# Order of the last two expert groups, and refills in halves for one more group, in a two-layer mixer + MoE kernel

**Profiler page.** How to read it: one execution, slowest core, us unless ns; L and a number is a source line. 1 busy time by engine, 2 the same in 40 slices (tenths; PEclk the granted TensorE clock), 3 DMA queues, 4 the chain that set the end, 5 groups by cost and what they waited for, 6 DMA issues and landing times.

```text
span 729.4 us, 9561 instructions
## 1 busy us (share of the span) xinstructions
PE 688.4 (94%) x3394; PEld 338.0 (46%) x3394; DVE 312.0 (43%) x825; ACT 164.5 (23%) x401; POOL 68.7 (9%) x94
## 2 busy tenths in 40 slices
PE   6999999899999999995999999989999999999966
PEld 3476444635444424342345855545544444234512
DVE  2278653554533412222253866445544333122303
ACT  2014433222111201121221144241211221121202
POOL 1046112000000000000011551310000000000000
PEclk9999999999999999998999998999999999999979
DMA  9990574188999999999799209632979999999992
GB/s 348 435 395 1 227 309 172 68 359 330 394 425 425 429 425 426 425 423 425 317 424 432 112 0 400 266 110 90 423 319 403 428 422 425 423 426 423 427 422 97
DMA packets 25041, 241.22 MB, mean 331 GB/s; under 512 B 2784, under 2 KB 3168, under 8 KB 4768
## 3 DMA queue, kind: packets, MB, share of 16 engines
q1 hardware_dynamic: 24992, 240.58, 79.7%
HBM read 239.52 MB, written 1.05 MB: 330 GB/s over the span
## 4 chain that ended last, share of the span: by engine, by line
PE 82%; DMA 11%; DVE 3%; SPq 1%; issue 1%; ACT 1%; DVEq 0%
PE bank L755 25%; PE bank L784 11%; DMA ring<-experts 10%; PE bank L532 8%; PE bank L631 8%; PE bank L727 7%; PE bank L544 6%; PE bank L796 5%; PE bank L558 4%; PE bank L769 1%; PE bank L614 1%; PE bank L745 1%; DMA x<-x_in 1%; PE bank L600 1%; PE bank L585 1%
## 5 line engine op out<-in xcount | busy, mean ns | idle before, releaser
L755 PE MATMUL bank<-ring,tokens 128*64 128x512 f32 (+1 forms) x704 | 191.7, 610 | 0.0
L1372 DVE TENSOR_SCALAR slot_home<-bank 128x256 fp32r<-128x256 f32 x26 | 11.0, 425 | 201.2 <-PE bank L771 201.2
L784 PE MATMUL bank<-ring,act_turned 128*64 128x512 f32 (+1 forms) x352 | 95.9, 598 | 0.9 <-ACT act_turned L1663 0.9
L755 PE MATMUL bank<-slot,tokens 128*64 128x512 f32 (+1 forms) x192 | 92.8, 625 | 0.0
L755 PEld LDWEIGHTS bank<-ring,tokens 128*64 128x64 f32 (+1 forms) x704 | 52.5, 128 | 72.1 <-issue 72.1
L755 PE MATMUL bank<-gate_up_slot,tokens 128*64 128x512 f32 (+1 forms) x160 | 75.3, 626 | 0.0
L1663 ACT COPY act_turned<-bank 128x256 f32<-128x256 f32 x26 | 9.7, 372 | 276.1 <-PE bank L771 276.1
L727 PE MATMUL bank<-selection,token_parts 128*128 128x256 f32 x448 | 68.5, 300 | 3.6 <-DVE selection L1243 3.6
L727 PEld LDWEIGHTS bank<-selection,token_parts 128*128 128x128 f32 x448 | 59.2, 198 | 21.9 <-issue 21.7
L631 PE MATMUL bank<-area,hT 128*128 128x512 f32 x128 | 61.6, 620 | 0.2
L532 PE MATMUL bank<-ring,hT 128*128 128x512 f32 x128 | 56.9, 602 | 0.3
(11 more groups left out here) (279 smaller groups left out, 839.8 us busy)
## 6 DMA issues: line engine op xcount, KB each, us to landing
ring<-experts SPq DMA_DIRECT2D x38, 2048.0 KB, 20.7
ring<-experts SPq DMA_DIRECT2D x56, 1024.0 KB, 19.6
gate_up_slot<-experts SPq DMA_DIRECT2D x10, 2048.0 KB, 22.5
slot<-experts SPq DMA_DIRECT2D x10, 2048.0 KB, 12.9
ring<-w_in SPq DMA_DIRECT2D x16, 1152.0 KB, 16.2
slot<-experts SPq DMA_DIRECT2D x16, 1024.0 KB, 12.2
hT<-experts SPq DMA_DIRECT2D x10, 1024.0 KB, 21.4
area<-w_out SPq DMA_DIRECT2D x2, 4096.0 KB, 29.7
```

Of the source, the lines that this page charges most:

```text
L755: mm = pe.matmul(bank[0][c:c + w, :], xT[:, p.par, k, p.off + c:p.off + c + w], up_w[slot_of(j)][:, k * 2 * FF:(k + 1) * 2 * FF], start=False,
L784: mm = pe.matmul(bank[1 + h][c:c + w, :], ag[:, k, c:c + w], down_w[slot_of(j)][:, k * D + h * 512:k * D + h * 512 + 512], start=(k == 0), ...
L1372: dve.tensor_scalar(home[:, :], bank[2][:, 0:SEQ], 0.0, None, ALU.is_gt).then_inc(home_ok.sem, 1)
```

**Starting point.**

| what | value |
|---|---|
| time, median of 3 | 730.35 us |
| profiled execution, its own time | 731.17 us |
| span of the profiled execution | 729.4 us |
| TensorE busy | 688.4 us (94%) |
| VectorE / ScalarE busy | 312.0 us (43%) / 164.5 us (23%) |
| DMA | 241.22 MB, mean 331 GB/s |
| chain that ended last, by engine | PE 82%, DMA 11%, DVE 3% |

**Task.**

```python
for l in range(DEPTH):                       # DEPTH = 2
    proj = rms_norm(x, norm1_g[l]) @ w_in[l]             # 1024 -> 2304
    mix  = [pool, RG-LRU, dilated attention] of proj, each normalised
    x = x + mix @ w_out[l]
    h = rms_norm(x, norm2_g[l])
    top_val, top_idx = top_k(h @ router_w + router_b, 4); gates = softmax(top_val)
    for each expert e and the tokens that chose it:
        gu   = h @ w_gate_up[e] + b_gate_up[e]           # 1024 -> 512
        gate = minimum(gu[:, :256], 7); up = clip(gu[:, 256:], -7, 7)
        y    = ((up + 1) * gate * sigmoid(1.702 * gate)) @ w_down[e] + b_down[e]   # 256 -> 1024
    x = x + sum over a token's four experts of gate * y
```

**Change tried.** The queue's program has one new branch at group 10: the down weights of places 27 and 28 are asked for ahead of the gate/up weights of places 29 to 32, behind the wait for group 9's down product. Group 2's refills (places 10 and 11) are asked for in halves. On TensorE, group 0's combine moves from the first turns to behind group 2's gate/up product. Group 11 is turned, taken down and combined ahead of group 12's gate/up product; VectorE and ScalarE follow the same order.

```diff
 def up_pieces(j):
-    return 2 if RING <= j < RING + 4 else 1
+    return 2 if RING <= j < RING + 6 else 1
...
                 for g in range(GROUPS):
                     free_up = [j for j in range(RING, N) if group_of[j - RING].n == g]
                     free_down = [j for j in range(RING, N) if group_of[j - RING].n == g - 1]
+                    if g == GROUPS - 3:
+                        sp_.wait_ge(*dn_ps.at(l, 2 * g))
+                        for j in free_down:
+                            load_down(j)
+                        free_down = []
...
-                        if p.n < 2 and k == KD // 2 - 1:
+                        if p.n < 3 and k == KD // 2 - 1:
                             mm.then_inc(gu_half.sem, 1)
...
                 def group_turn(p, before):
                     gate_up(p)
+                    if p.n == 2:
+                        combine(group[0])
                     turn(before)
...
                     gather(1, 1, 0)
                     down(group[0])
                     gather(1, 1, 1)
-                    combine(group[0])
                     gather(1, 1, 2)
                     gather(1, 1, 3, b=1)
...
-                group_turn(group[GROUPS - 1], group[GROUPS - 2])      # TensorE
-                turn(group[GROUPS - 1])
-                down(group[GROUPS - 1])
-                combine(group[GROUPS - 1])
+                for p in group[GROUPS - 2:]:
+                    if p.n == GROUPS - 1:
+                        gate_up(p)
+                    turn(p)
+                    down(p)
+                    combine(p)
...
-                group_turn(group[GROUPS - 1], group[GROUPS - 2])      # VectorE
-                homes(group[GROUPS - 1])
-                down_rest(group[GROUPS - 1])
+                for p in group[GROUPS - 2:]:
+                    if p.n == GROUPS - 1:
+                        swiglu(p, False)
+                    homes(p)
+                    down_rest(p)
...
-                group_turn(group[GROUPS - 1], group[GROUPS - 2])      # ScalarE
-                turned_out(group[GROUPS - 1])
-                down_out(group[GROUPS - 1])
+                for p in group[GROUPS - 2:]:
+                    if p.n == GROUPS - 1:
+                        tanh(p)
+                    turned_out(p)
+                    down_out(p)
```

More of the change, by code:

```diff
@@ L321, in build @@
         xT_dve, xT_act = counter("xT_by_dve", 2 * BATCHES), counter("xT_by_act", 2 * BATCHES)
-        gu_half = counter("gate_up_half_product", 2)
+        gu_half = counter("gate_up_half_product", 3)
         gu_ps, gu_rd = counter("gate_up_product", GROUPS), counter("gate_up_read", GROUPS, base=1)
```

**Estimate beforehand.** Each layer was taken to end on weights. Per layer -5.2 + 5.0 - 1.3 + 1.4 gave about -0.1, so -0.2 for both: 730.1 us, range 725.5 to 734.0.

**Outcome.** Run time stayed within half a per cent, up by 0.33%.

| | before | after |
|---|---|---|
| median, 20 runs each | 729.52 us (724.97 to 732.19) | 732.12 us (726.96 to 735.18) |
| ratio, 95% interval | 1 | 1.0033 [1.0018, 1.0048] |
| profiled execution: its own time / its span | 731.17 / 729.4 us | 732.75 / 731.0 us |

The kernel became slower by a third of a per cent, a small loss, but its interval lies clear of 1. The forecast was 730.1 us, a hair faster: the measured time lies inside the stated range of 725.5 to 734.0, and the sign of the forecast was wrong.

A forecast was written before the change was run, and what follows sets the result against it.

The forecast's parts named there:

- Group 11 finished inside the wait: End of each layer: only SwiGLU and turning left between group 12's two products, 3.3 us instead of 8.5, 5.2 less.
- Weights of group 12 landing 5.0 us later: End of each layer: 2 MB of down weights go ahead of 8 MB, delaying the last landing by 5.0 us.
- The moved combine: Between groups 1 and 3: only about 0.5 of 1.84 us won back, group 3 and its refills 1.4 us later per layer.
- Halves of group 2: Group 2's refills: halves fill an empty queue stretch, but it runs dry again ahead of group 3's refills; counted as nothing.
- The clock: Group 12's gate/up product: with about 4 us idle, clock falls half the time, 1.3 us gained per layer.

**Why the prediction was wrong.**

The forecast was 0.2 us faster than before; measured were 2.6 us slower. Main cause of the measured outcome: group 0's combine, moved behind group 2's gate/up product. It used to run while TensorE would have waited for VectorE's copy of gathered tokens. Moved, it leaves a wait of 1.2 us and comes on top later, so group 3's product, and with it the refills that feed the rest of the layer, start 1.54 us later in each layer, in every trace that has the move. With it alone put back the kernel took 730.27 us (0.9999 [0.9977, 1.0020]), against 732.12 us (1.0033 [1.0018, 1.0048]) for the whole change. The clearest evidence has TensorE's clock held at 2.4 GHz around group 12, by small products with unused results in its waits: so held, the whole change took 726.81 us (0.9962 [0.9945, 0.9978]), and the new end of the layer alone, without the move and the halves of group 2, 723.78 (0.9927 [0.9912, 0.9943]). The move and the halves (group 2's refills asked for in halves) together cost 3.0 us (2.6 by the ratios), and 2 x 1.54 is 3.1.

The forecast was a sum of five terms per layer. Point by point:

- **Group 11 finished inside the wait, 5.2 us less between group 12's two products.** Right: at a held clock the time from the start of its gate/up product to its down product went from 15.44 us to 10.36, 5.1 less.
- **Weights of group 12 landing 5.0 us later, behind 2 MB more.** Right in kind, a little too large: at a held clock its product starts 4.2 us later, counted from group 3's product. The loads did stay back to back at 410 to 430 GB/s. The Trainium skill, "DMA: Bandwidth & Descriptors", section "Bandwidth", puts the ceiling on the SBUF side at 435 GB/s, and these rows agree, as they lie just under it.
- **The moved combine, 1.4 us later.** Right: 1.54. Of the 1.84 us that the combine took, 0.37 was won back ahead of group 2's product (the forecast had 0.5), and the time from there to group 3's product grew by 1.91.
- **Halves of group 2, nothing.** Right for the queue, whose empty stretch only moved from about 532 to 549 to 552 us. At a held clock the combine's 3.1 us cover the whole 3.0 and leave nothing for them to cost, and from group 3's product to group 12's it is 162.5 and 162.8 us with them, 162.5 and 162.5 without. Without the clock held, the kernel with the new end alone took 732.54 us, and 730.27 with the halves added, while the mean granted clock went from 0.977 to 0.979. That this gain is all clock was not shown.
- **The clock, 1.3 us gained per layer.** This is the step that failed: "With about 4 us of idleness I expect the fall half the time". TensorE waited about 3 us for the weights instead of 7.45 and 6.31, and the clock still fell to 1.2 GHz in both layers; the product took 8.74 us, not 7.05. Before, it took 8.92 and 9.64 us, so the two layers together gained 1.1 us and not 2.6. And the term looked at one wait only. The new order exposes the SwiGLU of group 12, a second wait of 2.25 us with the turning behind it, and in the second layer the clock fell again there: the last down product took 4.78 us instead of 3.69, which is the 1.1 us again. Over many runs, holding the clock was worth 4.7 us to the kernel before (729.48 to 724.82), 5.3 us to the changed one (732.12 to 726.81) and 8.8 us to the kernel with only the new end (732.54 to 723.78). So the clock credit of 2.6 us was not there. By these medians it was a debit of 0.6, which their scatter does not tell from nothing.

Put together: with the clock left out, the terms of the prediction gave 2 x (-5.2 + 5.0 + 1.4) = +2.4 us, and the whole change against the kernel before, both with the clock held, measured +2.0 (1.7 by their ratios). That the sum came so near is in part luck: the same terms as measured give 2 x (-5.1 + 4.2 + 1.54) = +1.3. Adding -2.6 for the clock made the forecast -0.2. The +2.0 and the debit of 0.6 make up the measured +2.6 (732.12 - 729.52), as they must, since both come from the same medians. The wrong term was large enough to hide a loss that the other terms had found.

The Trainium skill, "TensorE: Matmul & The Clock Gate", Part 1, says that "the default state is throttled, and activity releases the throttle." The traces agree: the fall comes around the waits, it is over once the products have run for some microseconds (0.50 at 708 to 710 us, 0.95 at 710 to 712), and small products in the waits removed it. The prediction treated the lower clock as a penalty of one long wait, where it should have been asked of each wait that the new order leaves or opens.

What stays open: why the moved combine alone cost only 0.5 us (729.97 us, 1.0010 [0.9995, 1.0026]) with its shift of 1.54 us per layer in the trace. Its mean granted clock was higher, 0.982 against 0.979, which fits, but it was not run with the clock held. Without the clock held the parts do not add up: the move alone cost 0.5 us, the new end alone 3.1 us (732.54 us, 1.0039 [1.0020, 1.0057]), and the whole change 2.6. So how much each adds at the clock as granted is not settled. Nor was the change run with the old order of the loads.

**What to carry to other kernels.**

Before moving a piece of work off a spot, ask what it covers there: a combine of 1.84 us between two gathers was covering a 1.2 us wait, so it cost 0.4 us where it stood and 1.9 us elsewhere. Where a stage ends on weights and TensorE waits there, first hold its clock with throwaway products in the wait (4.7 us here, more than any reordering gave), and compare reorderings only then: without that, the new end of the layer read +3 us, and with it -1. When a sum of terms that rows show comes out on one side and a single term with a guessed chance turns it, forecast the side of the rows.

**What the runs showed of the hardware.**

- One kernel's executions spread by as much as 8 us (726.97 to 735.35), and the time followed the mean granted clock of each. In the twelve executions of the kernel with the new end alone the clock ran from 0.986 down to 0.972; in the six of the same kernel with small products in the waits it was 0.989 to 0.993, and the times lay within 2.2 us. One profile shows one draw of this: of those twelve the quickest was the one profiled, and its trace does not show what the median did.
- The clock fell around waits much shorter than the 7.45 and 6.31 us of the kernel before. Three kernels with the new end and no small products left six traced layers: it fell around all six waits for the weights (2.67 to 3.34 us), and around two of the six waits for VectorE (2.25 us, with the turning behind them). The same wait, then, did not always bring a fall.
- At a lowered clock the gate/up product of group 12 took 8.19 to 9.65 us in the ten layers of the five traces without small products around it, against 7.00 to 7.05 in the six layers with them: each fall cost 1.1 to 2.6 us of the critical path.
